# Triangular inverses: the mask products of levels one to four as 32x32 blocks

## The diff under test

In levels 1 to 4 each 64x64 product of a masked matrix and X is replaced by its two 32x32 diagonal blocks. Each of the four 32-row groups of the array works into a group of columns of its own: rows 0 to 31 into output partitions 64 to 95, 64 to 95 into 0 to 31, 32 to 63 into 96 to 127, 96 to 127 into 32 to 63. The off-diagonal blocks in PSUM are not written in these levels and keep the zeros of level 0. Levels 0, 5 and 6 and the updates of X stay as they were.

```diff
+        thirty_two = [(slice(a, a + 32), slice((a + HALF) % P, (a + HALF) % P + 32)) for a in (0, 64, 32, 96)]
...
+                        if 0 < l < last - 1:
+                            for f, t in thirty_two:
+                                c = slice(f.start % HALF, f.start % HALF + 32)
+                                ins = nc.tensor.matmul(half4(2 * n)[t, m, c], lhsT=nm[l % len(nm)][f, 4 * n + m, c],
+                                                       rhs=xx[f, n, 0, m, c], start=True, stop=True)
                             continue
                         for h, o in swapped:
                             if l:
                                 ins = nc.tensor.matmul(half4(2 * n)[o, m], lhsT=nm[l % len(nm)][h, 4 * n + m], rhs=xx[h, n, 0, m],
                                                        start=True, stop=True)
```

More of the change, by code:

```diff
@@ L1036, in inverse_pe @@
                                                    start=True, stop=True)
+                            continue
+                        if 0 < l < last - 1:
[3 more added lines that the diff above has]
+                                                       rhs=xx[f, n, 0, m, c], start=True, stop=True)
                             continue
```

## The computation

```python
# gated delta rule, per chunk of tokens (8 heads)
a_strict = jnp.where(strict, jnp.einsum('bhncd,bhnmd->bhncm', kb, k) * decay, 0.0)
lower = a_strict + jnp.eye(c, dtype=q.dtype)
sol = lax.linalg.triangular_solve(lower, rhs, left_side=True, lower=True)
...
# wkv7, per token (16 heads of 64); the kernel rewrites this scan in chunks
sa = jnp.einsum('bhvk,bhk->bhv', state, -kk_t)
state = (state * w_t[:, :, None, :] + sa[..., None] * (kk_t * a_t)[:, :, None, :]
         + v_t[..., None] * k_t[:, :, None, :])
```

## The kernel as it stood

| what | value |
|---|---|
| median of 3 runs | 2907.89 us (2906.74 to 2909.32) |
| profiled execution | 2906.49 us, span 2904.3 us |
| TensorE matmul busy | 2796.7 us (96%) |
| TensorE weight load busy | 2447.0 us (84%) |
| VectorE busy | 2011.6 us (69%) |
| ScalarE busy | 1437.4 us (49%) |
| chain that ended last, by engine | TensorE 85%, VectorE 8%, ScalarE 4% |
| chain, by line | L429 52%, L436 27%, L1040 1%, L1057 1% |
| mask products of wkv7 (L1040) | 640 records, 26.4 us busy |
| mask products of the delta rule (L1040) | 320 records, 12.8 us busy |

### One profiled run, no edit

How to read it: one execution, slowest core, us unless ns; L and a number is a source line. 1 busy time by engine, 2 the same in 40 slices (tenths; PEclk the granted TensorE clock), 3 DMA queues, 4 the chain that set the end, 5 groups by cost and what they waited for, 6 DMA issues and landing times.

```text
span 2904.3 us, 51160 instructions
## 1 busy us (share of the span) xinstructions
PE 2796.7 (96%) x19416; PEld 2447.0 (84%) x19416; DVE 2011.6 (69%) x2469; ACT 1437.4 (49%) x1859; POOL 184.6 (6%) x201
## 2 busy tenths in 40 slices
PE   7999999999999999999798999899989999999997
PEld 6888888888888888888687888788878888888886
DVE  6798886778646566566787666855877666575665
ACT  5545557566444444444666436544654444444443
POOL 3000000050000000000100000031220000000001
PEclk9999999999999999999999999999999999999998
DMA  5655554766666666656464434402536566655654
GB/s 190 192 184 177 166 170 148 222 196 196 189 188 188 188 188 188 188 187 189 120 199 131 132 110 124 138 4 68 187 116 203 189 188 189 188 187 189 189 188 130
DMA packets 482033, 486.70 MB, mean 168 GB/s; under 512 B 14944, under 2 KB 479840, under 8 KB 481872
## 3 DMA queue, kind: packets, MB, share of 16 engines
q1 hardware_dynamic: 480288, 478.55, 53.3%
q0 software_dynamic: 1584, 5.93, 0.6%
HBM read 481.28 MB, written 3.15 MB: 167 GB/s over the span
## 4 chain that ended last, share of the span: by engine, by line
PE 85%; DVE 8%; ACT 4%; issue 2%; POOL 1%; DMA 0%; ACTq 0%; POOLq 0%; SPq 0%; DVEq 0%
PE pg L429 52%; PE pg L436 27%; DVE lo L347 2%; PE p L1040 1%; ACT hi L309 1%; DVE work L753 1%; PE p L1057 1%; DVE xa L622 1%; PE p L1468 0%; POOL sq_sum L480 0%; PE pg L1738 0%; DVE work L380 0%; POOL work L474 0%; DVE half L377 0%; PE p L1217 0%
## 5 line engine op out<-in xcount | busy, mean ns | idle before, releaser
L347 DVE TENSOR_TENSOR lo<-raw,hi 128x1024 fp32r<-128x1024 f32 x894 | 1086.1, 1233 | 647.6 <-ACT hi L309 643.1
L309 ACT ACTIVATE hi<-raw 128x1024 fp32r<-128x1024 f32 x894 | 938.8, 1059 | 1109.7 <-PE pg L436 1049.6
L429 PE MATMUL pg<-xa,hi 128*128 128x512 f32 x4224 | 1071.8, 396 | 11.6 <-DVE xa L622 8.1
L429 PEld LDWEIGHTS pg<-xa,hi 128*128 128x128 f32 x4224 | 762.6, 190 | 154.2 <-issue 10.7
L429 PE MATMUL pg<-xb,hi 128*128 128x512 f32 x3004 | 760.6, 395 | 21.9 <-DVE xb L488 16.2
L429 PEld LDWEIGHTS pg<-xb,hi 128*128 128x128 f32 x3004 | 543.7, 190 | 123.3 <-issue 17.8
L436 PEld LDWEIGHTS pg<-xa,lo 128*128 128x128 f32 x4224 | 576.0, 191 | 53.8 <-DVE lo L347 12.0
L436 PE MATMUL pg<-xa,lo 128*128 128x256 f32 x4224 | 591.0, 283 | 6.7 <-DVE lo L347 5.9
L436 PEld LDWEIGHTS pg<-xb,lo 128*128 128x128 f32 x3004 | 411.3, 191 | 34.6 <-DVE lo L347 5.2
L436 PE MATMUL pg<-xb,lo 128*128 128x256 f32 x3004 | 421.0, 283 | 3.0 <-DVE lo L347 3.0
L319 ACT ACTIVATE half<-pg 128x512 f32<-128x512 f32 x220 | 128.6, 585 | 84.1 <-PE pg L436 82.3
(11 more groups left out here) (408 smaller groups left out, 1665.6 us busy)
## 6 DMA issues: line engine op xcount, KB each, us to landing
raw<-w_in SPq DMA_DIRECT2D x264, 512.0 KB, 4.2
raw<-ffn_w SPq DMA_DIRECT2D x256, 512.0 KB, 4.1
raw<-w_up SPq DMA_DIRECT2D x128, 512.0 KB, 3.9
raw<-w_down SPq DMA_DIRECT2D x128, 512.0 KB, 4.4
raw<-w_o SPq DMA_DIRECT2D x32, 512.0 KB, 4.6
raw<-w_out SPq DMA_DIRECT2D x32, 512.0 KB, 4.4
raw<-w_sb_out SPq DMA_DIRECT2D x16, 512.0 KB, 4.7
raw<-w_conv_out SPq DMA_DIRECT2D x16, 512.0 KB, 4.6
```

Of the source, the lines that this page charges most:

```text
L309: nc.scalar.activation(hi[:, slot], raw[:, slot], ACT.Copy).then_inc(hi_ready, 1)
L347: nc.vector.tensor_tensor(lo[:, slot], raw[:, slot], hi[:, slot].bitcast(F32), ALU.subtract).then_inc(lo_ready, 1)
L429: nc.tensor.matmul(pg[:, par, t, :], lhsT=hi[:, slot, k, c:c + P], rhs=g.x[:, kk, :], start=(j == 0 and k == 0), stop=False)
```

## A guess before measuring

The prediction took TensorE to bound the kernel where the change acts. A 5 us gain in mask phases, less 3 us for shape changes and some hidden gain, was summed to -2 to -4 us: 2905 us, range 2898 to 2915 us.

## Measured

Run time stayed within half a per cent, up by 0.24%.

| | before | after |
|---|---|---|
| median of 15 runs | 2905.74 us | 2913.31 us |
| ratio, 95% interval | | 1.0024 [1.0016, 1.0031] |
| profiled execution / its span | 2906.49 / 2904.3 us | 2913.65 / 2911.5 us |
| instructions (all engines) | 51160 | 52696 |
| TensorE matmul busy | 2796.7 us | 2793.5 us |

The kernel is slower by 0.24%, some 7 us (the medians lie 7.6 us apart), while TensorE is busy for 3.2 us less. One of the 15 executions after took 11386.63 us; the ratio leaves it out, and nothing on record tells its cause. Lines of the kernel after are seven higher behind the new block: the 32x32 products are L1042, the updates of X are L1064 and L1067.

A forecast was written before the change was run, and what follows sets the result against it.

The forecast's parts named there:

- TensorE is the limit: Delta rule's stretch and a wkv7 round: TensorE busy 137.03 of 145 us and 23.05 of 25 us, so savings mostly count.
- a phase falls from 0.93 to 0.47 us of issue: Mask product phases, 24 in six inverses: 11 us at most, nothing if 14.5 ns a record is the limit; 5 us taken.
- some of it hides behind the copy and the subtraction: Mask product levels: some gain hides behind the same level's ScalarE copy and VectorE subtraction; no separate size given.
- some 17 new changes of tile shape: wkv7's levels three and four, beside 64x64 products: about 17 new shape changes, 0.17 us weight load idle, 3 us.
- The sum of -2 to -4 us: Whole kernel: phase gain, shape change cost and hidden part together give about -2 to -4 us.
- The strongest way to the slower side: Mask phases: 20 ns a record, 1.28 us a phase, 8 us lost plus 3 us shape changes, 2919 us; slower chance 0.21.

## Afterwards

### Why the prediction was wrong

Forecast was a gain of 2 to 4 us, 2905 us; measured was a loss of some 7 us, 2913.31 us. This lies in the stated range of 2898 to 2915 us, but no term of the forecast leads there.

The main cause: in the wkv7 rounds TensorE ran out of instructions. The change doubles the products of a phase, 1536 more instructions in all, and they are read in pieces of 256. TensorE could not pass on to a piece sooner than some 2.2 us after its read began, and from stop to stop a piece took some 3.4 us or more; the wkv7 rounds, which are one run of short products, now use pieces up faster than that. The stops at the pieces' borders grew from 3.64 to 14.83 us, by 11.2 us. The rounds as a whole grew by 8.71 us, so 2.5 us were gained there beside the stops (this is the remainder, and not measured by itself), and the delta rule's part gained 1.46 us. With two of the four 32x32 blocks of each triangle left out, at the same length of the phase and with the same tile shapes, the stops were 2.99 us and the kernel took 2902.52 us.

Point by point:

- *That TensorE is the limit, so that time off the mask products mostly comes off the end.* This is the step that failed, in wkv7. TensorE was busy for 107.66 of 119.58 us there before, which was taken as time of the array; the supply of instructions was put at nothing. It was near its limit too: 3.64 us of stops at the same borders were in the trace before, as waits for "issue" of 0.5 to 0.9 us, and the forecast passed over them. Busy time fell by 1.7 us and the stage grew by 8.7 us.
- *That a phase falls from 0.93 to 0.47 us of issue if records can follow every 7 ns, 11 us in 24 phases, and not at all if 14.5 ns is the limit; half of it, 5 us, was taken.* The gain was there, and larger than taken. The phase shown took 0.79 us in place of 1.15, one record every 9.5 ns. Added up over the records, the delta rule's eight phases fell from 10.4 to 7.6 us, and the sixteen of wkv7 from 21.2 to 16.8 us with two of the four blocks left out, where few stops fall into them: 7.3 us in all.
- *That some of it hides behind the copy and the subtraction.* Some of it was lost on the way: of the delta rule's 2.9 us 1.46 us came off its part. In wkv7, with two blocks left out, 3.3 of 4.4 us came off the rounds beside the stops. Which wait took the rest was not traced.
- *That some 17 new changes of tile shape cost 3 us, 0.17 us each.* This was too much. The 0.17 us stand before the mask product after the change as before it. New in wkv7 are eight waits of 0.04 us where a 64x64 weight load follows a 32x32 one, 0.3 us. With two blocks left out, shape changes and all that was hidden cannot have cost more than the missing 1.2 us together (an estimate from the sums above).
- *The sum of -2 to -4 us.* 5 us less 3 us leave 2, and what hides takes off more; no term leads to 4.
- *The strongest way to the slower side: a small record needs the issue of the fastest seen or more, 20 ns, 2919 us.* The side was right, the way was not. Records were issued faster than ever, one every 9.5 ns, for as long as there were instructions; the limit lay in the reading of 256 instructions at a time.

The Trainium skill, in "Advanced Engine Details and Errata", section "ISA Cache", says that a line of the cache holds 16 KB, 256 instructions, and that there are only two lines. The trace agrees with the size of a line: packets of 16384 bytes, and stops only where the instruction number has one remainder by 256. The same section gives TensorE 128 KB, which would be eight such lines and not two; how many there are no run here shows. The section gives no time for reading a line; at the stops after the change it was 2.2 to 2.9 us from the read's start to TensorE's going on.

### What to carry to other kernels

Count instructions as well as array time before cutting products into smaller ones: here, where one piece of 256 TensorE instructions (some 128 records) after another would have been used in less than about 3.4 us, TensorE stopped at the borders, however fast its products were. Where long records stood beside the smaller tiles, as in the delta rule's part, no such stops came; that part took 1.46 us less, but with the change there alone the kernel took 2905.92 us against 2906.08 us, no clear gain. A wait for "issue" that strikes untouched lines at a fixed step in the instruction number is the sign to look for in the trace before, and the packets of the instruction queue give the step.

### What the runs showed of the hardware that was not expected

- On a 64x64 tile a record with 32 moving columns took as long as one with 64: 64 records of 32 columns on two tiles took 2.06 us, 32 of 64 columns 1.15 us, 29 ns a record in both. The Trainium skill says in "TensorEngine Tiling (Array Packing)", section "Instruction Overhead", that a matmul has about 60 cycles of overhead, so that few columns take as long as 60. That is in line with these two. But with 32 moving columns as well, a 32x32 tile took 37 ns a record where a 64x64 tile took 58 ns, so in these runs the time went with the size of the tile and not with the moving columns.
- A 32x32 tile takes a record about every 37 ns, and not half of the 58 ns of a 64x64 tile: 32 records on two tiles took 0.77 us, 64 on four tiles 0.79 us. So a quarter of the weights and half of the columns made a record only about a third shorter.
- TensorE issued a record with its weight load every 9.5 ns on four tiles; the fastest in the kernel before was 14.5 ns.
